# Low parts of six weight chunks per layer: from VectorE to GpSimd

## The edit

In each layer, the ticks 13, 15, 17, 19, 21 and 23 no longer make `w_lo` on DVE; POOL makes it with the same subtraction. POOL waits for `w_hi` of that chunk and for the chunk before it to be counted, and DVE, before its own next chunk, waits for POOL's.

```diff
--- before.py
+++ after.py
@@ -215,6 +215,7 @@
 TICKS = [("u", i) for i in range(4)] + [("d", 0)] + [("g", i) for i in range(8)] + [("x", i) for i in CONV_ORDER] \
     + [("z", i) for i in range(8)]
 CONV_AT = [kind for kind, _ in TICKS].index("x")
+POOL_LOW = range(CONV_AT, CONV_AT + 12, 2)
 
 S5_TILES = S5_PAIRS // 4
 CHUNKS = T // 4
@@ -224,6 +225,11 @@
 
     t, odd = divmod(k - first, 2)
     return t if odd == 0 and 0 <= t < S5_TILES else None
+
+
+def weights_up_to(l, k):
+
+    return RING + RING + l * LAYER + MIX + k + 1
 
 
 def build(nc, a, out):
@@ -1535,6 +1541,13 @@
                 n.due("chunk_used")
                 pos[0] += 1
 
+            def skip_convert():
+
+                n.due("hi_ready")
+                n.due("chunk_used")
+                n.one("weights_ready")
+                pos[0] += 1
+
             def wait_used(c):
 
                 dve.wait_ge(s["chunk_used"], n.peek("chunk_used", c - pos[0]))
@@ -1869,7 +1882,7 @@
                     if 1 <= i <= count:
                         convert((c0 + i - 1) % RING)
 
-            def mixer():
+            def mixer(l):
                 for k, (kind, i) in enumerate(TICKS):
                     if k == 0:
                         s5_rows_a()
@@ -1915,7 +1928,12 @@
                             ssd_inputs(i - 1)
                         if i >= 2:
                             ssd_outputs(i - 2)
-                    convert((MIX + k) % RING)
+                    if k in POOL_LOW:
+                        skip_convert()
+                    else:
+                        if k - 1 in POOL_LOW:
+                            dve.wait_ge(s["weights_ready"], weights_up_to(l, k - 1))
+                        convert((MIX + k) % RING)
                 ssd_inputs(7)
                 ssd_outputs(6)
                 ssd_outputs(7)
@@ -1961,7 +1979,7 @@
                 ffn()
                 post_norm()
                 pre_norm(16, (2,))
-                mixer()
+                mixer(l)
                 post_norm()
                 pre_norm(32, ((C_OUT + 3) % RING,))
                 ffn()
@@ -2234,6 +2252,14 @@
 
         @block.gpsimd
         def _(pool):
+            def low_weights(l, k):
+
+                slot = (MIX + k) % RING
+                pool.wait_ge(s["hi_ready"], RING + weights_up_to(l, k) - 2 * RING)
+                pool.wait_ge(s["weights_ready"], weights_up_to(l, k - 1))
+                tt(w_lo[:, slot, :], raw[:, slot, :], w_hi[:, slot, :].bitcast(F32), SUB)\
+                    .then_inc(s["weights_ready"], 1)
+
             n = Count()
             g = nc.gpsimd
             tt, ts = g.tensor_tensor, g.tensor_scalar
@@ -2253,6 +2279,8 @@
                     tt(d, d, gmask[:, (i // 2) % 2, :], MULT).then_inc(s["masked"], n.one("masked"))
 
             for l in range(DEPTH):
+                for k in POOL_LOW:
+                    low_weights(l, k)
                 for i in range(8):
                     ssd_masks(i)
```

## The computation

```python
def mixer(u, w_in, ...):
    proj = u @ w_in
    z, xbc, dt_raw, u5, g_a, g_b = jnp.split(proj, SPLITS, axis=-1)
    y_a = ssd_branch(z, xbc, dt_raw, ...) @ w_branch_a      # causal conv of width 4 over xbc, then the chunked SSD
    y_b = s5_branch(u5, ...) @ w_branch_b                   # complex diagonal scan over time
    merged = jax.nn.sigmoid(g_a) * y_a + jax.nn.sigmoid(g_b) * y_b
    return merged @ w_out
```

## Where the time went without the edit

| | |
|---|---|
| median of 3 executions | 3344.52 us (3342.95 to 3344.95) |
| profiled execution: time, span | 3345.39 us, 3343.6 us |
| PE busy | 3044.8 us (91%) |
| DVE busy | 2232.6 us (67%) |
| ACT busy | 1740.1 us (52%) |
| POOL busy | 67.1 us (2%) |
| `w_lo` on DVE, line 1533 | 313 times, 2288 ns each |
| chain that ended last | PE 74%, DVE 19%, ACT 4% |

### Profiler output for the unedited kernel

The page is one execution under the profiler, slowest core; times in us unless marked ns, Lnnn a source line. Parts: engine busy times, 40 slices in busy tenths (PEclk is TensorE's granted clock), DMA queues, the critical chain, the costliest instruction groups (busy, mean ns, idle before and its releaser), DMA issues.

```text
span 3343.6 us, 55969 instructions
## 1 busy us (share of the span) xinstructions
PE 3044.8 (91%) x22901; PEld 2802.1 (84%) x22901; DVE 2232.6 (67%) x2622; ACT 1740.1 (52%) x1894; POOL 67.1 (2%) x68
## 2 busy tenths in 40 slices
PE   8988899979989888999899988987769999999997
PEld 7987888979989878888789878985469999999996
DVE  5569985655555699947555555554348888888887
ACT  4444458334444545593344434443247666666665
POOL 0000003000000000040000000000000000000000
PEclk9988889989999989899999989997679999999999
DMA  7543332446545533334465435542048999999996
GB/s 229 188 135 112 89 102 89 152 149 180 188 158 188 157 114 90 102 102 137 135 198 183 158 135 168 187 164 88 0 162 305 338 348 319 320 318 350 337 319 223
DMA packets 485882, 619.82 MB, mean 185 GB/s; under 512 B 31841, under 2 KB 436211, under 8 KB 485747
## 3 DMA queue, kind: packets, MB, share of 16 engines
q1 hardware_dynamic: 485747, 617.90, 56.0%
HBM read 616.81 MB, written 1.05 MB: 185 GB/s over the span
## 4 chain that ended last, share of the span: by engine, by line
PE 74%; DVE 19%; ACT 4%; issue 3%; DMA 1%; DVEq 0%; SPq 0%; ACTq 0%
PE PS L597 11%; PE PS L650 11%; PE PS L599 11%; PE PS L598 11%; PE PS L870 5%; PE PS L871 4%; PE PS L872 4%; DVE w_lo L1533 4%; PE PS L1032 3%; PE PS L1033 2%; PE PS L1034 2%; DVE conv_out L1800 1%; ACT w_hi L1107 1%; PE PS L921 1%; ACT w_hi L1464 1%
## 5 line engine op out<-in xcount | busy, mean ns | idle before, releaser
L597 PE MATMUL PS<-x_hi,w_hi 128*128 128x256 f32 x3360 | 974.7, 290 | 12.6 <-DVE x_lo L1978 7.1
L1533 DVE TENSOR_TENSOR w_lo<-raw,w_hi 128x2048 fp32r<-128x2048 f32 x313 | 711.4, 2288 | 396.6 <-ACT w_hi L1107 396.3
L598 PE MATMUL PS<-x_hi,w_lo 128*128 128x256 f32 x3360 | 965.8, 287 | 0.0
L599 PE MATMUL PS<-x_lo,w_hi 128*128 128x256 f32 x3360 | 964.9, 287 | 0.0
L1107 ACT ACTIVATE w_hi<-raw 128x2048 fp32r<-128x2048 f32 x313 | 598.6, 1913 | 396.7 <-PE PS L650 249.3
L597 PEld LDWEIGHTS PS<-x_hi,w_hi 128*128 128x128 f32 x3360 | 660.9, 197 | 23.8 <-issue 12.4
L598 PEld LDWEIGHTS PS<-x_hi,w_lo 128*128 128x128 f32 x3360 | 661.0, 197 | 1.9
L599 PEld LDWEIGHTS PS<-x_lo,w_hi 128*128 128x128 f32 x3360 | 660.1, 196 | 0.0
L870 PE MATMUL PS<-w_hi,x_hi 128*128 128x256 f32 x1488 | 429.2, 288 | 10.1 <-DVE x_lo L2152 8.4
L872 PE MATMUL PS<-w_lo,x_hi 128*128 128x256 f32 x1488 | 422.1, 284 | 0.0
L871 PE MATMUL PS<-w_hi,x_lo 128*128 128x256 f32 x1488 | 422.1, 284 | 0.0
(11 more groups left out here) (391 smaller groups left out, 4399.6 us busy)
## 6 DMA issues: line engine op xcount, KB each, us to landing
raw<-in_w_gu_moe_dram SPq DMA_DIRECT2D x98, 1024.0 KB, 8.5
XC<-in_w_gu_moe_dram SPq DMA_DIRECT2D x80, 1024.0 KB, 8.9
raw<-in_w_in_dram SPq DMA_DIRECT2D x64, 1024.0 KB, 5.8
raw<-in_w_down_moe_dram SPq DMA_DIRECT2D x48, 1024.0 KB, 8.5
raw<-in_ffn_w_gate_dram SPq DMA_DIRECT2D x44, 1024.0 KB, 5.3
raw<-in_ffn_w_up_dram SPq DMA_DIRECT2D x44, 1024.0 KB, 6.7
raw<-in_ffn_w_down_dram SPq DMA_DIRECT2D x44, 1024.0 KB, 5.0
G<-in_w_down_moe_dram SPq DMA_DIRECT2D x40, 1024.0 KB, 8.9
```

The costliest lines, as they stand in the source:

```text
L597: mm(dst, w_hi[:, slot, w0:w0 + P], hi, start=start, stop=False, skip_group_check=True)
L598: mm(dst, w_lo[:, slot, w0:w0 + P], hi, start=False, stop=False, skip_group_check=True)
L599: return mm(dst, w_hi[:, slot, w0:w0 + P], lo, start=False, stop=True, skip_group_check=True)
L1533: tt(w_lo[:, slot, :], raw[:, slot, :], w_hi[:, slot, :].bitcast(F32), SUB)\
```

## On the chip

The kernel now needs 0.86% more time.

The changed kernel takes 3373.47 us (3373.05 to 3374.05) against 3344.73 us before: a ratio of 1.0086 with a 95% interval of 1.0072 to 1.0100, so 28.7 us slower.

A forecast was written before the change was run, and what follows sets the result against it. DVE was taken to bound the convolution ticks. Each subtraction removed frees 2.2 us, contention takes back 1.6 to 2.5 us; likeliest net 0.4 us on each of eight chunks, about 3 us: 3341.5 us, range 3332 to 3350.

The forecast's parts named there:

- DVE is the bound of the convolution ticks, and four subtractions per layer, 2.2 us each, lie on the chain: Convolution ticks: the chain of waits runs through DVE without idle time; eight subtractions in all free at most 17.6 us.
- POOL's lateness costs nothing: High part ready at 369.8 us; DVE finished the low part only at 379.85 us, so POOL being late costs nothing.
- POOL takes at most 5.3 us per chunk: POOL's subtraction: 1.00 us for 384 elements per partition, scaled to 2048, is at most 5.3 us.
- DVE makes a third of its pace during the overlap, and loses 1.6 to 2.5 us per chunk: DVE operations with two SBUF inputs slow beside POOL's 3.7 to 5.3 us of traffic; the loss nearly eats the 2.2 us.
- The chunks of ticks 21 and 23 lie off the chain: In tick 21 the chain passes to PE before that tick's subtraction, so moving these two chunks gains nothing.
- The strongest way to the other side: POOL holds DVE's two-input operations for its full 5.3 us; about 3 us lost per chunk, also in tick 21; near 3353 us.

## Afterwards

### Why the prediction was wrong

The forecast was 3341.5 us, a gain of 3 us; the kernel came out 28.7 us slower. **The main cause is that POOL's subtraction shuts DVE out for its whole length: the first DVE operation with two SBUF inputs that comes up during it is held for 3.7 to 4.4 us, where the subtraction that DVE was spared had cost 2.2 us.** With POOL running such work in the kernel before, nobody waiting for it and nothing taken from DVE, the kernel took 27.2 us longer; the changed kernel with all its waits and POOL's work cut to 8 columns was 24.4 us faster than before.

The Trainium skill states this in "SBUF — State Buffer", section "SBUF: two separate sides": a VectorE instruction with two SBUF inputs and a GpSimd instruction that reads SBUF need the same pair of ports, the one that starts first has it for its whole length, and the other fully blocks. The trace agrees: 5.05 us instead of 0.68 us for a DVE operation beside a POOL instruction of 5.10 us.

The terms, one by one:

- *DVE is the bound of the convolution ticks, and four subtractions per layer, 2.2 us each, lie on the chain: right.* With POOL's work cut to 8 columns the stretch from tick 13 to tick 21, where the chain passes from DVE to PE, fell from 106.2 to 97.3 us, four times 2.2 us.
- *POOL's lateness costs nothing: right as far as the trace shows.* In the changed kernel no wait of PE, ACT or DVE in the convolution ticks of either layer is ended by POOL's low parts or by a load, and the run with 8 columns has every new wait and is faster than before.
- *POOL takes at most 5.3 us per chunk: right.* It took 4.50 us undisturbed, and 5.10 us at most.
- *DVE makes a third of its pace during the overlap, and loses 1.6 to 2.5 us per chunk: this step failed.* The hold was 3.7 to 4.4 us. The pace came from a DVE product in the kernel before that took 0.79 us instead of 0.43 us beside a 1.00 us POOL instruction. The numbers were read as a slower pace; they were a full stop. That product started at 566.60 us, POOL ended at 567.11 us and the product at 567.39 us: it waited until POOL was nearly done and then ran its usual 0.4 us. The same trace has this pair just before it:

```profile
564.89 1.00 POOL L2253 TENSOR_TENSOR work<-work 128x384 f32<-128x384 f32 x1 [5.88 <-ACT work L1251]
...
565.58 0.59 DVE L1844 TENSOR_TENSOR XC<-XC,conv_out 128x256 f32<-128x256 f32 x1
```

This product overlaps POOL for 0.31 us, the other one for 0.51 us, and both end 0.28 us after POOL does. A stop ends with the POOL instruction, so its size is the POOL instruction's length less the little that DVE got done before it ran into it. With 4.50 us for a chunk that is about 4 us. It also does not matter that a quarter of DVE's operations have one SBUF input: DVE works in order, and all stand behind the first that is held.

- *The chunks of ticks 21 and 23 lie off the chain: right for what they give back, wrong for what they take.* The sum put the loss of tick 21 at nothing, though even its own 1.6 to 2.5 us, in two layers, would have eaten the 3 us of gain. The hold of tick 21 falls before the hand-over to PE. With the change in tick 21 alone the kernel took 3354.42 us, 8.7 us more than the one before. In tick 23 the hold was 4.3 us; before the change DVE had stood idle there for 3.8 us ahead of its next subtraction, and the hold moved little (the stretch behind the hand-over took 32.6 us instead of 32.3).
- *The strongest way to the other side was named as POOL holding DVE's two-input operations for its full length, at 3353 us.* The mechanism was the right one, but 3353 us does not follow from it: 5.3 us less the 2.2 us given back, on eight chunks, and 5.3 us in each tick 21 are 35 us, near 3380 us. So even the way to the slower side was priced too low by its own mechanism.

The sum as measured, for the first layer: five holds of 4.3, 4.4, 4.2, 3.9 and 3.7 us (ticks 13 to 21) are 20.5 us; 8.8 us are given back; 1.8 us are added where the hold of tick 13 delays PE, PE delays ACT, and DVE waits for ACT's high part in tick 14. That is 13.5 us, and the windows show 119.7 against 106.2 us. With 0.3 us behind the hand-over, and two layers, it is 27.6 of the 28.7 us. PE's clock has a part in the 1.8 us: PE had waited 5.44 us for the held operation, the granted clock was then 0.50 to 0.53 for 9 us, and ACT's eviction came 12.6 us after PE's start instead of 8.6 us. Without these 4.0 us, by an estimate from the wait of 1.8 us, DVE would not have had to wait. That the 1.8 us come by way of PE and its clock is read from the trace and was not tried by itself.

### What to carry to other kernels

Before elementwise work goes from a saturated VectorE to GpSimd, compare GpSimd's time for it with VectorE's: in these traces VectorE got next to nothing done of an operation with two SBUF inputs while a GpSimd instruction read SBUF. So the move gains only if the hold is shorter than what is taken away, or falls where VectorE waits anyway or works on operands of which one lies in PSUM (such an operation ran at its usual 0.82 us beside GpSimd). A two-input subtraction of 2048 f32 takes 4.5 us on GpSimd and 2.3 us on VectorE, and loses; a copy on GpSimd, put in place of that subtraction, takes 1.9 us and did not lose. When an operation is stretched beside another engine, look at when it ends: an end that hangs on the other's end is a stop, whose size grows with the other's length.

### What the runs showed of the hardware that was not expected

TensorE's granted clock changed what a wait was worth. Before the hand-over from DVE to PE in tick 21, PE waited 3.08 us for DVE in the kernel before, and in the 6 us that followed the granted clock was about half. With POOL's work cut to 8 columns PE was idle for only 0.7 us there, and the clock stayed at 1.00; with POOL copying, it was idle for 0.7 us too, and the clock was 1.00 in the whole stretch that followed. The windows (us, length, busy time of PE, its weight loads, DVE, ACT and POOL, granted clock, DMA share, GB/s), before:

```profile
447.00:450.70 3.70, 0.62 (x44) 0.45 (x34) 3.56 (x6) 3.65 (x4) 0.00 (x0) 1.00 0.86 261
450.70:454.50 3.80, 3.80 (x80) 3.60 (x80) 3.70 (x8) 0.34 (x1) 0.00 (x0) 0.59 0.08 26
454.50:457.00 2.50, 2.50 (x18) 2.38 (x15) 2.46 (x4) 0.63 (x1) 0.00 (x0) 0.50 0.00 0
```

and with POOL's work cut to 8 columns:

```profile
437.00:440.90 3.90, 3.16 (x83) 2.93 (x82) 3.78 (x5) 3.88 (x5) 0.54 (x1) 1.00 0.84 251
440.90:444.00 3.10, 3.06 (x84) 2.80 (x85) 3.02 (x6) 2.61 (x3) 0.04 (x1) 1.00 0.66 146
```

0.50 is the lower of the two levels, 1.2 GHz. In the first layer the stretch behind the hand-over took 29.2 us instead of 32.3 at the same work, 3.1 us on top of the 8.9 us that DVE's shorter ticks gave. So a wait that is removed ahead of a PE-bound stretch can be worth more than its length, which the forecast had not counted on.
